# Matrix products on unscaled rows: the RMS norm's scale moves from ahead of a product to the copy out of its bank

## The edit

Apart from `norm0`, no norm is made ahead of its product any more. The raw rows of `h` are turned (by PE, out of `h` itself), with the column gain applied where the turned rows leave their banks as before. The row scale `r` is worked out meanwhile and applied by ACT as the `scale` of the copy out of the product's bank, row tile by row tile (two instructions of 128 x 256 where there was one of 128 x 512). The first four column tiles of `h` are turned ahead of the last piece of the preceding product (piece 7 of an output matrix, the last sixth of a swiglu's last chunk, the last gate chunk of a `ple`), the other four behind it, and the first chunk takes its column tiles in the order in which they come. A swiglu scales ACT's SiLU by `r` and, where its sum is added to `h`, multiplies by `r` once more. The router works on unscaled logits (the difference of the best two is scaled), and its operand is made directly from the turned rows. `final1` and `final2` are folded into the norm behind them: the column gains are multiplied once at the start, both row scales are worked out one after the other (`scale_twice_dve`), and `h` is written scaled afterwards. The meta tokens of block 3 are normed, turned and split inside the spatial layer. In `ple` the product chunk is moved ahead of the last two gate chunks. The last swiglu and `final3` work by half rows, and the result is stored in two transfers.

```diff
+def turn_columns(T, k, b, t):
+    for n in range(2):
+        kt = 2 * b + n
+        ins = T.e.transpose(k.ps[:, 4 + b, (n * NT + t) * P:(n * NT + t + 1) * P], k.h[:, t, kt * P:(kt + 1) * P],
+                            k.const("ident"))
+def turn_first(T, k, turned="turned"):      # turn_pair 0 and 1: column tiles 0 to 3, both row tiles
+def turn_last(T, k, t, turned="turned"):    # column tiles 4 to 7 of row tile t
+def last_halves_pe(T, k, router=False):
+    for n in (4, 5, 6):
+        for part in range(2):
+            half_pe(T, k, n, part)
+    T.e.wait_ge(added, T.passed[added.num] + 2)
+        turn_first(T, k)
+    for part in range(2):
+        half_pe(T, k, 7, part)
+def first_products(T, k, sem, bank):
+    wait_split(T, k.main, c)
+        T.e.wait_ge(sem, T.passed[sem.num] - 1)
+    turn_last(T, k, 0)
+    T.e.wait_ge(parts, T.passed[parts.num])
+    products(0, range(4))
+        T.e.wait_ge(sem, T.passed[sem.num])
+    turn_last(T, k, 1)
+    products(1, range(4))
+    for b in range(2):
+        T.e.wait_ge(*T.next(parts))
+        for t in range(NT):
+            ins = products(t, range(4 + 2 * b, 6 + 2 * b))
+def deferred_act(A, k, gain, sem, first, last, twice=False, start=False):
+    turn_act(A, k, TWO, 4, k.xT[0], gain, at=4)
+    if start:
+        split_high(A, k, k.main, A.chunk)
+    A.step(square_act(A, k, 0))                       # columns 0 to 511, one instruction for each row tile
+    preload(A, k, ACT.Sqrt)
+    turn_act(A, k, TWO, 4, k.xT[0][:, 4:8, :], gain, at=6, k0=4)
+    A.tell(square_act(A, k, 1), k.s["squared"])
+    roots_act(A, k, twice)
+def scale_twice_dve(V, k):
+        ins = V.e.tensor_tensor(gained[:, t, :], k.h[:, t, :], k.wide[:, 0, :], ALU.mult)
+    var, tmp = mean_dve(V, k)
+    newton(V, k, r1, var, tmp)
+    V.e.wait_ge(*V.next(k.s["squared"]))
...
+    newton(V, k, r, var, tmp)
+    V.tell(V.e.tensor_tensor(r, r, r1, ALU.mult), k.s["scaled"])
+        V.step(V.e.tensor_scalar(k.h[:, t, :], gained[:, t, :], r1[:, t:t + 1], None, ALU.mult))
 def evac_act(...):
+        for t in range(NT):
+            ins = A.e.activation(dst[:, t, at:at + CW], got[:, t, :], func or ACT.Copy, scale=r[:, t:t + 1])
 def dense_pe(T, k, u):
+        T.tell(sums(part, 0, 0, c), k.s["ffn_made"])
+        T.tell(sums(part, 1, 0, c), k.s["ffn_made"])
+        T.tell(sums(part, 0, 1, c), k.s["ffn_made"])
+            turn_first(T, k)
+        return sums(part, 1, 1, c)
-    for b in range(4):
-        ins = T.e.matmul(k.ps[:, b, :], zero, zeros, start=False, stop=True, skip_group_check=True)
 def ple_pe(...):
+    T.tell(first_products(T, k, sem, 0), k.main.used)
+    turn_pe(T, k, lambda t, rows: p_tm[:, t, :], TWO, 2, at=2)
+    ple_gate_pe(T, k, 1)
+    ple_product_pe(T, k, pT)
+    ple_gate_pe(T, k, 2)
+    turn_pair(T, k, 0)
+    turn_pair(T, k, 1)
+    ple_gate_pe(T, k, 3)
+    turn_pair(T, k, 2)                                # pair 3 is turned inside the next first chunk, first_pairs_pe
 def ple_act(...):
+    A.e.wait_ge(k.main.used, A.chunk + 1)             # the last gate chunk has read xT
+    pair(0)
+    sigmoid(3)
+    preload(A, k, ACT.Sqrt)
+    for b in (1, 2, 3):
+        pair(b)
 def block2_act(A, k):
-    norm_act(A, k, k.h_tile, TWO, D, "mix0", k.xT)
     before_attention_act(A, k)
     mixer_act(A, k)
```

More of the change, by code:

```diff
@@ L1546, in odd_pe @@
     parts_made(T, k)
[L1547 to L1550 removed]
+    last_halves_pe(T, k)
 def odd_act(A, k):
@@ L2127, in __init__, with router_operand_act @@
         self.more = self.most[:, 1:2].bitcast(I32)
-        self.xs = k.area(SWI, KT, P)
-        self.hn = k.mix
+        self.xs = k.proj[:, 0:KT * SEQ].rearrange("p (k s) -> p k s", k=KT)
+def router_operand_act(A, k, half):
+    xs = Route(k).xs
+    A.e.wait_ge(k.s["heads_turned"], A.next(k.s["heads_turned"], 2)[1] - 1)
+    for n in range(2):
+        kt = 4 * half + n
+        ins = A.e.activation(xs[:, kt, :], k.ps[:, 4 + 2 * half, n * SEQ:(n + 1) * SEQ], ACT.Copy,
+                             scale=k.col("ffn1", kt))
+    A.tell(ins, k.s["xs_act"])
@@ L2154, in route_act @@
+    preload(A, k, ACT.Exp)
+    scaled(A, k)
+    for t in range(NT):
+        ins = A.e.activation(k.mix[:, t, :], k.h[:, t, :], ACT.Copy, scale=scale_of(k)[:, t:t + 1])
+    A.tell(ins, s["normed"])
     A.e.wait_ge(*A.next(s["diff"]))
```

803 lines of the change are left out of this document (510 added, 293 removed).

## What the kernel has to compute

```python
def rmsnorm(x, g):
    return x * lax.rsqrt(jnp.mean(x * x, axis=-1, keepdims=True) + 1e-6) * g

# block 1, two layers (gated linear attention with sliding windows; MoBA), then a norm
h = h + layer(rmsnorm(h, norm_gain[i]))
x = rmsnorm(h, final_gain)
# block 2, layer 0, then layer 1, then a norm
h = h + mixer(rms_norm(h, ln_mix[0]))                # w_in, rotary attention, short convolution, w_out
h = h + swiglu(rms_norm(h, ln_ffn[0]), w1, w3, w2)   # (silu(x@w1) * (x@w3)) @ w2
h = h + sigmoid(rms_norm(h, ln_ple[0]) @ gate) * (p[0] @ proj)
h = h + spatial(rms_norm(h, ln_mix[1]))              # gelu(x@w_in), layer norm, spatial gating, w_out
h = h + moe(rms_norm(h, ln_ffn[1]))                  # 2 of 8 experts, each a swiglu
h = h + sigmoid(rms_norm(h, ln_ple[1]) @ gate) * (p[1] @ proj)
x = rms_norm(h, final_norm)
# block 3 (16 meta tokens go ahead of the rows)
h = h + hybrid_mixer(rmsnorm_3(h, attn_norm_g))      # two kinds of attention
h = h + swiglu_3(rmsnorm_3(h, ffn_norm_g))
out = rmsnorm_3(h, final_norm_g)
```

## Where the time went without the edit

| | us |
|---|---|
| median of 3 runs | 2161.79 |
| profiled execution, its own time | 2159.16 |
| its span, first to last instruction | 2157.7 |
| PE busy | 1956.4 (91%) |
| DVE busy | 1413.6 (66%) |
| ACT busy | 1197.9 (56%) |
| mean granted PE clock | 0.953 |

### One profiled run, no edit

The page is one execution under the profiler, slowest core; times in us unless marked ns, Lnnn a source line. Parts: engine busy times, 40 slices in busy tenths (PEclk is TensorE's granted clock), DMA queues, the critical chain, the costliest instruction groups (busy, mean ns, idle before and its releaser), DMA issues.

```text
span 2157.7 us, 38250 instructions
## 1 busy us (share of the span) xinstructions
PE 1956.4 (91%) x13379; PEld 1755.6 (81%) x13379; DVE 1413.6 (66%) x2163; ACT 1197.9 (56%) x1946; POOL 30.5 (1%) x60
## 2 busy tenths in 40 slices
PE   7988879799978969999999999999998678989997
PEld 6868769699968868888888888888884667769996
DVE  5554656755445658888888888888883545655554
ACT  6435445444344447777777777777772445444443
POOL 0000000000000000000000000000000011200000
PEclk9989989899989979999999999999999779999999
DMA  8425233355534519898989898989993422224552
GB/s 291 157 67 178 84 129 127 121 175 175 180 126 157 166 49 335 320 344 309 355 309 352 311 346 314 348 310 350 327 351 140 151 80 89 69 78 148 183 175 87
DMA packets 128262, 451.08 MB, mean 209 GB/s; under 512 B 15039, under 2 KB 19808, under 8 KB 127922
## 3 DMA queue, kind: packets, MB, share of 16 engines
q1 hardware_dynamic: 119808, 436.26, 58.6%
q10 hardware_dynamic: 8370, 13.68, 1.9%
HBM read 448.81 MB, written 4.22 MB: 210 GB/s over the span
## 4 chain that ended last, share of the span: by engine, by line
PE 65%; DVE 14%; ACT 9%; issue 8%; DMA 3%; ACTq 1%; DVEq 0%; SPq 0%
PE ps L253 19%; PE ps L254 18%; PE ps L255 18%; DVE low L238 5%; ACT high L229 5%; DMA ring<-in_stream 3%; PE ps L351 2%; PE ps L851 2%; ACT work L417 1%; PE ps L2267 1%; PE ps L834 1%; DVE work L590 1%; DVE xT_low L376 1%; PE ps L2231 1%; PE ps L755 1%
## 5 line engine op out<-in xcount | busy, mean ns | idle before, releaser
L238 DVE TENSOR_TENSOR low<-ring,high 128x1024 fp32r<-128x1024 f32 x832 | 984.0, 1221 | 305.7 <-ACT high L229 302.0
L253 PE MATMUL ps<-high,xT_high 128*128 128x256 f32 (+1 forms) x3256 | 958.8, 294 | 21.7 <-DVE xT_low L376 14.2
L229 ACT CAST high<-ring 128x1024 fp32r<-128x1024 f32 x832 | 838.6, 1053 | 187.9 <-PE ps L255 172.0
L254 PE MATMUL ps<-low,xT_high 128*128 128x256 f32 (+1 forms) x3256 | 941.8, 289 | 0.0
L255 PE MATMUL ps<-high,xT_low 128*128 128x256 f32 (+1 forms) x3256 | 938.2, 288 | 0.0
L253 PEld LDWEIGHTS ps<-high,xT_high 128*128 128x128 f32 x3256 | 617.3, 190 | 41.5 <-DVE xT_low L376 15.5
L254 PEld LDWEIGHTS ps<-low,xT_high 128*128 128x128 f32 x3256 | 617.6, 190 | 12.0
L255 PEld LDWEIGHTS ps<-high,xT_low 128*128 128x128 f32 x3256 | 616.4, 189 | 9.2
L253 PE MATMUL ps<-high,smallT_high 128*128 128x512 f32 (+2 forms) x582 | 242.3, 416 | 10.7 <-DVE smallT_low L595 4.7
L255 PE MATMUL ps<-high,smallT_low 128*128 128x512 f32 (+2 forms) x582 | 224.9, 386 | 0.0
L254 PE MATMUL ps<-low,smallT_high 128*128 128x512 f32 (+2 forms) x582 | 224.2, 385 | 0.0
...
## 6 DMA issues: line engine op xcount, KB each, us to landing
ring<-in_stream SPq DMA_DIRECT2D x832, 512.0 KB, 5.5
bias_rows<-bias_line ACTq DMA_DIRECT2D x2, 1536.0 KB, 13.4
...
```

The source lines that it names most:

```text
L229: A.e.copy(k.high[:, slot, cols], k.ring[:, slot, cols]).then_inc(flow.high_made, 1)
L238: V.e.tensor_tensor(k.low[:, slot, cols], k.ring[:, slot, cols], k.high[:, slot, cols].bitcast(F32), ALU.subtract).then_inc(flow.split, 1)
L253: T.e.matmul(out, x[0], w[0], start=start, stop=False, **more)
L254: T.e.matmul(out, x[0], w[1], start=False, stop=False, **more)
```

## Forecast, written ahead of the run

PE, 91% busy, bounds the kernel; time is won only where it stands still or runs at its lower clock. Gains of 98.0 less 2.7 give 95.3, taking 2159.2 to 2063.9; 2.6 more for the median gives 2066.5 us, range 2050 to 2086.

## Timing with the edit

Change in run time: -4.6%.

| | us |
|---|---|
| before, median of 4 runs | 2161.58 |
| changed, median of 4 runs (2059.70 to 2067.14) | 2064.04 |
| ratio, with its 95% interval | 0.9543 (0.9519 to 0.9566) |
| changed, the profiled execution | 2065.79 |
| its span | 2064.3 |

What follows compares the result with a forecast made beforehand.

Steps and rivals of the forecast that it cites:

- The plain boundaries: At norm1, ffn0 and ffn3: the norm leaves the path, 8 us won at each, 24 in all.
- The mixer: Block 1 to the mixer's chunk 2: scales, `h` and angles still hold up its split; only 1.3 us won.
- ple0 and mix1: Swiglu's end through ple0 to the spatial layer's chunk 0: a norm and four adds leave the path, 24.7 us won.
- Router: From the last product ahead of the router to the gathering: 14.6 us instead of 27.6, 13.0 won.
- Experts to block 3: Experts' end through ple1 to block 3's chunk 2: 30.5 us won; T, 1712.3, ends ple1's gates, product and transposes.
- End: Last product to the stored result: half-row work takes 11.2 us instead of 15.7, 4.5 won.
- Costs elsewhere: Outside the boundaries: 0.7 us for meta tokens' transposes in the spatial layer, 2 for copies in two instructions.
- The clock at the boundaries (1): Rival: short holes still lower PE's clock at six boundaries other than the mixer's, 3.0 us each: 2084; chance 0.12.
- The wait that moves to the copy (2): Rival: scale and chunk 0's copy come 3 us later, PE loses 2 us at five boundaries: 2077; chance 0.09.
- The larger gain (3): Rival: the angles don't gate the mixer's chunk 2, gain there 16 instead of 1.3: 2052; chance 0.07.
- The SiLU (4): Rival: swiglus' SiLU in two instructions, 66 times, lengthens the chain; at 2 us each, 2198; chance 0.01.
- The stream (5): Rival: the stream of weights, not PE, sets the end at the boundaries; 2162 stays; chance 0.01.

Runs made afterwards that it cites:

- `norm1_old`: Changed kernel with only the norm between block 1's two layers made as before, copies behind it in one instruction: 2071.80 us, ratio 0.9564.
- `turn_late`: Changed kernel with the first eight transposes back behind the last piece at norm1, the mixer, ffn0 and ffn3: 2073.88 us, ratio 0.9581.
- `all_early`: Changed kernel with mixer angles later, positions' transfer early, c0+2's split in the scales' holes, Sqrt load behind ple's pairs, ple1's first weight splits earlier: 2052.98 us.
- `load_after`: Changed kernel with the Sqrt table's load in each ple behind the three pairs instead of ahead of them: 2062.18 us, ratio 0.9540.
- `whole`: Changed kernel with blocks 1 and 2's copies, sigmoids and SiLU in one instruction, both row tiles taking row tile 0's scales: 2062.98 us, ratio 0.9535.
- `angles_late`: Changed kernel with the mixer's rotary-angle work behind the splits of chunks c0+2 and c0+3 instead of ahead: 2057.45 us, ratio 0.9505.
- `holes`: Changed kernel with the mixer's angles behind c0+3's split and c0+2's split in ACT's and DVE's idle time between the scales: 2052.82 us, ratio 0.9503.

## Review

### Why the prediction was right, and which terms were not

The total was nearer than its terms: two errors of opposite sign nearly cancelled, and that was luck.

**The plain boundaries** were right in mechanism and size: 8.7, 7.7 and 8.7 for 8 each. `norm1_old` (at `norm1`) and `turn_late` (at all three) show that they are the scale's way (6.7; 5.7 in `ffn0`) and the halves (2.0).

**The mixer** was right in mechanism: two scales, `h`, angles and split in one line, shown by taking the angles out (7.6 us up to chunk 2) and the split out (4.1 more). The size was off by 2.3: the hole was 10.4 for 11.7, and the lower clock cost 2.3 for 3.0 (chunk 2 took 7.95 from 302.63 to its signal, instead of 5.66).

**ple0 and mix1** were 0.6 off. Gate 3 ended at 643.2; pair 0's and pair 1's products started 1.9 and 4.8 us behind it (1.9 and 5.2 in the sum). PE's holes are shorter than those because its transposes of pairs 2 and 3 lie in them.

**Router**: 14.3 for 13.0, and 13.4 to 13.6 in the nine profiles with the lower of the two clocks (0.75). The sum had no term for the clock here; before, it was 0.68 over the same chunks.

**Experts to block 3** was the largest error of a boundary, 4.0 (the forecast's own terms add up to 30.4, not 30.5). No experiment undid this boundary, or `ple0` and the router, as a whole; their accounts rest on rows. Two steps failed. That "the sum of two tiles (2.35) and the read of the register stay" is wrong: the change adds the experts' result in four parts, and only the last, 0.69, stands behind the last product:

```profile
1614.72 0.69 DVE L2724 TENSOR_TENSOR h<-h,ps 128x512 f32<-128x512 f32 x1 [6.18 <-PE ps L2647]
```

And "chunk 2 needs ACT to have gone through the second squares, both roots, two splits": T + 20.3 did not gate it. With T measured 46.2 us behind the last product of the experts (47.8 in the sum), PE went from chunk 0 on to chunk 2 without a wait and ended chunk 2 at T + 23.5 (26.0 in the sum).

**End**: 3.6 and 5.1 in two profiles, for 4.5; the difference is the clock.

**Costs elsewhere** was the term that failed: 2.7 in the sum, 11.7 measured. I had priced instructions that the change adds (two copies take 0.84 for 0.58, 0.26 more and not 0.36). Of those, the spatial layer shows 1.6: 0.8 at the meta tokens' transposes (0.7 in the sum) and 0.8 at the chunk that waits for a copy. What the runs showed besides is in good part PE's clock, at other places than in the profile of before:

- Block 3's attention: 3.2 or 0.5, by the windows above.
- Block 1's second layer: 3.2 in both profiles, 1.8 to 3.3 in the eight others with the same code there. Some of it is the clock: the granted clock is 0.75 from 250 to 255 us of the changed kernel and 1.00 from 252 to 259 of the one before, around the same attention steps. About half is not: `all_early` had the clock of before over this stretch (0.96) and still lost 1.8.
- Ahead of `norm1`: 1.6 and 2.8, of which 1.4 and 2.5 ahead of the end of the very first chunk. In `load_after` and `whole`, the same program up to there, these are 0.1 and 0.0, so they vary from execution to execution.
- The experts' stream: 1.9 and 3.4, at a clock of 1.00, so not by the clock. The waits for DVE that come and go there are not explained.

Why the clock falls in one execution and not in the next stays open. The boundaries' surplus of 7.0 and this loss of 9.0 nearly cancelled, so the sum was nearer (2 us) than its terms.

**The rivals.** The clock at the boundaries (1): in the first profile it stayed at 1.00 at `norm1`, `ffn0`, `ple0` and `ffn3` (160.9 to 180, 395 to 412, 600 to 655 and 1860 to 1885 us). At the mixer it fell behind 10.4 us, and also behind 3.2 (7.5 us for chunk 2 in `angles_late`). It fell too at the router (0.80) and behind the experts (0.85 from 1614 to 1660, where the sum had one chunk at the lower clock), and in three other profiles at the start of `ple0`. So the rival was true in part. Where the clock fell in some profiles and not in others it cost 0.8 (router) and 1.5 us (`ple0`), not 3. The wait that moves to the copy (2): at no boundary of the changed kernel, once for 0.54 us in the spatial layer, and 0.67 us in `holes`; at `norm1` the copy of chunk 0 ended 0.6 ahead of its need (0.9 in the sum). The larger gain (3), had the angles not been in the way, was 16 in the text; `holes` made it 15.3, and 13.2 by the mixer's end. The SiLU (4): 0.0, at 44 of them. The stream (5) did not set the end: the time fell by 97.5 us with the same 414 chunks.
